# Differential attention: one factor per row in the combination, the first normalisation moved into the head's norm

**Profiler page.** How to read it: one execution, slowest core, us unless ns; L and a number is a source line. 1 busy time by engine, 2 the same in 40 slices (tenths; PEclk the granted TensorE clock), 3 DMA queues, 4 the chain that set the end, 5 groups by cost and what they waited for, 6 DMA issues and landing times.

```text
span 1320.8 us, 17867 instructions
## 1 busy us (share of the span) xinstructions
PE 1236.2 (94%) x6557; PEld 993.6 (75%) x6557; DVE 779.0 (59%) x1096; ACT 509.4 (39%) x780; POOL 386.3 (29%) x262
## 2 busy tenths in 40 slices
PE   4967999899999999999999989898999999999995
PEld 2726888788888887888788767576788888878883
DVE  7677777868965444242964777866754444442323
ACT  3353453344433343142333455545253343342311
POOL 4950100234644233000204352500234444440001
PEclk9988999889998999999999999989899999999997
DMA  7578544245843223322133222211022222223311
GB/s 296 196 320 196 192 191 191 96 160 188 290 158 117 74 96 107 117 96 96 49 124 96 80 65 79 65 64 64 33 96 95 95 95 95 95 98 125 102 58 64
DMA packets 26697, 162.21 MB, mean 123 GB/s; under 512 B 4496, under 2 KB 4816, under 8 KB 8400
## 3 DMA queue, kind: packets, MB, share of 16 engines
q1 hardware_dynamic: 25632, 161.15, 34.7%
q10 hardware_dynamic: 1008, 0.28, 0.1%
HBM read 152.76 MB, written 2.10 MB: 117 GB/s over the span
## 4 chain that ended last, share of the span: by engine, by line
PE 75%; DVE 9%; issue 3%; ACT 2%; POOL 0%; DVEq 0%; ACTq 0%
PE psum L1743 16%; PE psum L1745 16%; PE psum L1744 16%; PE psum L1866 6%; PE psum L1868 5%; PE psum L1867 5%; PE psum L1946 1%; PE psum L1921 1%; PE psum L1906 1%; PE psum L1907 1%; PE psum L1908 1%; PE psum L1610 1%; DVE stat L1460 1%; DVE wlo L1182 1%; PE psum L1792 1%
## 5 line engine op out<-in xcount | busy, mean ns | idle before, releaser
L1743 PE MATMUL psum<-hhi,whi 128*128 128x512 f32 x960 | 382.4, 398 | 1.9 <-DVE hlo L1323 1.4
L1745 PE MATMUL psum<-hhi,wlo 128*128 128x512 f32 x960 | 376.5, 392 | 0.0
L1744 PE MATMUL psum<-hlo,whi 128*128 128x512 f32 x960 | 376.3, 392 | 0.0
L1182 DVE TENSOR_TENSOR wlo<-raw,whi 128x2048 fp32r<-128x2048 f32 x81 | 194.5, 2402 | 177.4 <-ACT whi L682 177.4
L682 ACT ACTIVATE whi<-raw 128x2048 fp32r<-128x2048 f32 x80 | 153.1, 1914 | 164.4 <-PE psum L1868 146.1
L536 POOL TENSOR_TENSOR ca<-ca,cb 128x512 f32<-128x512 f32 x44 | 141.9, 3226 | 247.9 <-ACT ca L791 247.9
L1743 PEld LDWEIGHTS psum<-hhi,whi 128*128 128x128 f32 x960 | 181.9, 190 | 42.5 <-issue 2.3
L1745 PEld LDWEIGHTS psum<-hhi,wlo 128*128 128x128 f32 x960 | 181.6, 189 | 38.9
L1744 PEld LDWEIGHTS psum<-hlo,whi 128*128 128x128 f32 x960 | 182.0, 190 | 35.9
L1351 DVE SCALAR_TENSOR_TENSOR ca<-psum,convp,ca 128x511 f32<-128x511 f32 x44 | 33.0, 749 | 218.5 <-ACT ca L787 218.5
L1866 PE MATMUL psum<-ghi,whi 128*128 128x512 f32 x352 | 137.2, 390 | 1.5 <-DVE wlo L1182 1.5
(11 more groups left out here) (335 smaller groups left out, 1674.0 us busy)
## 6 DMA issues: line engine op xcount, KB each, us to landing
raw<-in_units SPq DMA_DIRECT2D x92, 1024.0 KB, 4.8
ada_raw<-in_ada_w SPq DMA_DIRECT2D x24, 1024.0 KB, 8.0
ada_ring<-in_ada_w SPq DMA_DIRECT2D x24, 1024.0 KB, 4.7
qk_sw<-ca SPq DMA_DIRECT2D x32, 128.0 KB, 2.3
u<-in_x_blocks SPq DMA_DIRECT2D x1, 2048.0 KB, 7.8
x<-in_x_t SPq DMA_DIRECT2D x1, 2048.0 KB, 8.5
out_t<-x SPq DMA_DIRECT2D x8, 256.0 KB, 2.0
bc_par<-in_s_bc SPq DMA_DIRECT2D x1, 1024.0 KB, 5.4
```

The costliest lines, as they stand in the source:

```text
L1182: TT(wlo[:, s, :], raw[:, s, :], whi[:, s, :].bitcast(F32), ALU.subtract).then_inc(split_lo, 1)
L1743: M(out, w_hi, hi[:, k, :], start=(k == 0), stop=False)
L1744: M(out, w_hi, lo[:, k, :], start=False, stop=False)
L1745: return M(out, w_lo, hi[:, k, :], start=False, stop=(k == KT - 1))
```

**Starting point.**

| | before |
|---|---|
| time, median of 3 runs | 1324.6 us (1319.28 to 1325.88) |
| profiled execution: its own time / its span | 1322.58 us / 1320.8 us |
| TensorE (PE) busy over the span | 1236.2 us, 94% |
| VectorE (DVE) busy | 779.0 us, 59% |
| ScalarE (ACT) busy | 509.4 us, 39% |
| GpSimd (POOL) busy | 386.3 us, 29% |
| stretch 783 to 805 us, about one head: PE / DVE / POOL busy | 20.23 / 17.39 / 9.17 us of 22 |
| stretch 862 to 884 us, the last head's attention: PE / DVE / POOL busy | 22.00 / 15.72 / 1.27 us of 22 |

**Task.**

```python
        s = jnp.einsum("bqhcd,bkhcd->bhcqk", q[:, q0:kend], k[:, :kend]).astype(f32)
        ...
        p = jax.nn.softmax(jnp.where(mask, s, -jnp.inf), axis=-1)
        attn = (p[:, :, 0] - lam * p[:, :, 1]).astype(v.dtype)
        outs.append(jnp.einsum("bhqk,bkhe->bqhe", attn, v[:, :kend]))
    o = jnp.concatenate(outs, axis=1)
    o = rms_norm(o, subln_g) * (1.0 - lambda_init)
```

**Change tried.** The first component is no longer divided by its row sum when the two are combined. The second component gets one factor per row, -lambda times the first sum over the second, and one operation adds it to the raw first component. The factor left out, the reciprocal of the first sum, is kept for each row (`rec`, two heads deep) and multiplied in the norm: twice into the sum of squares, once into the norm's factor. The norm has 16 steps in place of 13.

```diff
+        rec = sb("rec", [P, 2, 2, QT])
...
-                nc.vector.reciprocal(st[:, 6:8], st[:, 4:6]).then_inc(att_step, 1)
+                nc.vector.reciprocal(rec[:, s, :, qt], st[:, 4:6]).then_inc(att_step, 1)
                 dve.wait_ge(att_step, 8 * h + (2 * qt + 1))
-                TS(prob[:, pb, 1, 0:width], prob[:, pb, 1, 0:width], st[:, 7:8], col[:, 6:7],
+                TS(st[:, 6:7], rec[:, s, 1, qt:qt + 1], st[:, 4:5], col[:, 6:7],
                    ALU.mult, ALU.mult).then_inc(att_step, 1)
                 dve.wait_ge(att_step, 8 * h + (2 * qt + 2))
...
-                STT(att[:, pb, 0:width], prob[:, pb, 0, 0:width], st[:, 6:7],
-                    prob[:, pb, 1, 0:width], ALU.mult, ALU.add).then_inc(att_ready, 1)
+                STT(att[:, pb, 0:width], prob[:, pb, 1, 0:width], st[:, 6:7],
+                    prob[:, pb, 0, 0:width], ALU.mult, ALU.add).then_inc(att_ready, 1)
...
                 lk(nc.vector.tensor_reduce(v, sq[:, 0, :].rearrange("p (t e) -> p t e", t=QT), AXX, ALU.add))
+                lk(TT(v, v, rec[:, s, 0, :], ALU.mult))
+                lk(TT(v, v, rec[:, s, 0, :], ALU.mult))
                 lk(TS(v, v, 1.0 / P, EPS, ALU.mult, ALU.add))
...
                     lk(STT(d, t, 1.5, d, ALU.add, ALU.mult))
                     if i == 0:
                         yield
+                lk(TT(d, d, rec[:, s, 0, :], ALU.mult))
```

More of the change, by code:

```diff
@@ L72 @@
 ROUND = 1.5 * 2.0 ** 23
-HEAD_STEPS = 13
+HEAD_STEPS = 16
 RSQRT_MAGIC = float(0x5F3759DF)
@@ L1461, in row_max, with combine @@
                                         negate=True).then_inc(nmax_ready, 1)
-            def combine(h, qt):
+            def combine(h, s, qt):
                 pb, width = qt % 2, (qt + 1) * P
@@ L1474, in combine, with head_norm @@
                     dve.wait_ge(attt_psum, 4 * h + (qt - 1))
-                STT(att[:, pb, 0:width], prob[:, pb, 0, 0:width], st[:, 6:7],
-                    prob[:, pb, 1, 0:width], ALU.mult, ALU.add).then_inc(att_ready, 1)
-            def head_norm(h):
+                STT(att[:, pb, 0:width], prob[:, pb, 1, 0:width], st[:, 6:7],
+                    prob[:, pb, 0, 0:width], ALU.mult, ALU.add).then_inc(att_ready, 1)
+            def head_norm(h, s):
                 k = [0]
@@ L1520, in head @@
                 a_ = h - 2
-                norm = iter(()) if first else head_norm(a_ - 1)
+                norm = iter(()) if first else head_norm(a_ - 1, 1 - s)
                 row_max(a_, 0)
-                combine(a_, 0)
+                combine(a_, s, 0)
                 row_max(a_, 1)
                 next(norm, None)
-                combine(a_, 1)
+                combine(a_, s, 1)
                 row_max(a_, 2)
@@ L1532, in head @@
                 next(norm, None)
-                combine(a_, 2)
+                combine(a_, s, 2)
                 row_max(a_, 3)
@@ L1539, in head @@
                     split(1)
-                combine(a_, 3)
+                combine(a_, s, 3)
             half_low(1, 1, 0)
@@ L1559, in _ @@
             head(HEADS + 1, 1, None, split=spare_low)
-            for _ in head_norm(HEADS - 1):
+            for _ in head_norm(HEADS - 1, 1):
                 pass
```

**Estimate beforehand.** The prediction took TensorE's wait, once in each head, for the second query tile's `att` as the narrow place. Five heads' delay of 7 us added to 1324.6 us gave 1331.6 us, range 1324 to 1338.

**After the run.** Slower: a run takes 0.86% more time than it did.

| | before | changed |
|---|---|---|
| time, median of 4 runs | 1324.37 us (1319.28 to 1325.88) | 1334.29 us (1331.34 to 1336.77) |
| ratio to the kernel before | 1 | 1.0086, 95% interval 1.0067 to 1.0105 |
| span of the profiled execution | 1320.8 us | 1329.5 us |
| TensorE's mean granted clock | 0.970 | 0.961 |
| VectorE busy | 779.0 us | 776.6 us |

The account below looks back on a forecast made before the run.

Parts of the forecast that it names:

- TensorE waits for the second tile's `att`: Attention stage, once in each head: TensorE stands 1.20 us until VectorE has written the second query tile's `att`.
- Beside GpSimd the number of VectorE's operations counts, not their width, so two more steps push the norm back by about 2.4 us: First part of the head's norm: VectorE and GpSimd alternate single operations, so two added products delay `att` about 2.4 us.
- The new one-column product would wait as the wide one did: Combination in each tile: the one-column product replacing the 256-column one (1.05 us) waits as long beside GpSimd.
- `att` is 1.4 us later, once GpSimd has ended: Second tile: GpSimd's row ends at 790.93, then `att` runs free, ending near 791.2, 1.4 us later; TensorE waits it out.
- Five heads at 1.4 us give 7 us: Attention stage: the later `att` also shifts the next row maximum; over five heads the kernel loses 7 us.
- The wide products saved in other tiles give nothing: Other tiles: the wide products removed lie where TensorE doesn't wait, so they save nothing.
- The third product, late in the norm, costs nothing: Late in the norm: such an operation takes 0.15 us while TensorE has other work.
- The way to the other side that was named: New small operations don't wait for GpSimd, 1.05 us falls under 0.2, TensorE's wait shrinks about half a microsecond per head: 1321 us.

**Why the prediction was right in direction and short in size.**

The main cause is where the two products into the norm's sum of squares were put: ahead of the second tile's `att`, while GpSimd runs its rotary products. Put alone into the kernel before, as products by ones, they took it from 1321.67 to 1331.22 us; left out of the changed kernel, its time fell to 1315.20 us, below the kernel before. They cost twice: in the head that was followed step by step TensorE's transposition of that `att` (its turn) came 1.16 us later, and the work behind the longer wait took 1.00 us more, as TensorE's granted clock fell.

- **TensorE waits for the second tile's `att`.** It held: that wait grew from 1.20 to 2.36 us in this head, and the two products alone made it 2.77 us.
- **Beside GpSimd the number of VectorE's operations counts, not their width, so two more steps push the norm back by about 2.4 us.** It held for the norm: its steps ended 2.47 us later behind the row maximum. Four columns took 1.19 to 1.22 us beside GpSimd, and 0.17 us where GpSimd paused within such a stretch. The Trainium skill, on the page "SBUF — State Buffer", section "Who interferes with whom", says that an operation of VectorE with two inputs in SBUF contends with GpSimd's reads for a shared port, and that whichever came first holds it for its whole instruction. The trace agrees for the products of two tiles (1.22 us), and shows a reciprocal with one input untouched (0.17 us).
- **The new one-column product would wait as the wide one did.** This step failed: it took 0.27 us in the middle of GpSimd's work, where the wide product had taken 1.05 us. The mistake was to carry the slowness of the four-column steps over to one column.
- **`att` is 1.4 us later, once GpSimd has ended.** The delay was 1.16 us: from the row maximum to the turn 7.07 us became 8.23 us. Of the 2.47 us that the norm came later, the narrow product gave back 0.78 us and `att` itself 0.53 us (0.84 us in place of 1.37 us). `att` did end just behind GpSimd's row of products, as the prediction has it (0.28 us behind); but that row ended 7.89 us behind the row maximum, where it had ended 8.16 us behind it in the kernel before, and that is the difference from 1.4 us.
- **Five heads at 1.4 us give 7 us.** This is the term that was mis-sized. Four heads became 2.1 us longer each (86.07 to 94.57 us for the four) and the fifth 1.31 us. The delay of 1.16 us is only about half of what a head lost; what was left out is TensorE's clock. Behind the wait of 2.36 us the granted clock fell to a mean of 0.68, and the stretch from the turn to the fourth tile's row maximum took 5.39 us in place of 4.39 us. With matmuls that only fill the wait, the clock stayed at 1.00 and the stretch took 4.39 us, though `att` came no earlier; in the four heads together that gave 3.3 us.
- **The wide products saved in other tiles give nothing.** Nearly so: the first two heads got 0.77 us shorter together. In the four heads the product saved in the second tile did count; without the two early products the changed kernel is 0.5% faster than the one before.
- **The third product, late in the norm, costs nothing.** It took 0.16 us where it stands, and from the end of the seventh head to the end of the kernel the time was 0.03 us longer.

The sum was short by about 3 us, and the measured 1334.29 us still lies inside the range given. That it came so near is in part luck: a delay put 0.2 us too long in each head stood against a clock that was put at nothing and cost 1.00 us. The way to the other side that was named needed small operations that don't wait for GpSimd. That is true of the one-column product, which was half of it, and not of the two products in the norm.

**What to carry to other kernels.**

Before a small operation is added to VectorE, look in the trace at what its neighbours of the same form cost in that very place: beside GpSimd a product of four columns cost 1.2 us and a one-column factor 0.27 us, where a product of 256 columns had cost 1.05 us. The price there belongs to the form and the place and can't be worked out from the width; a form that has no like in the trace has an open price. Replacing a wide operation by a narrow one paid (0.5% with the early products left out), and moving its share into a chain ahead of a waited-for result took it back and more. A wait that the trace shows on TensorE can have a second price when it grows: read the granted clock of the stretch behind it, here and wherever the same trace already has a longer wait.

**What the runs showed of the hardware that wasn't expected.**

In the third to sixth head, TensorE's granted clock fell behind a wait that had grown from about 1.2 to 2.4 us: from the second tile's row maximum to its turn TensorE was busy for 5.87 of 7.07 us with a clock of 1.00 afterwards, and for 5.87 of 8.23 us with a mean of 0.68 afterwards, between the levels of 2.4 and 1.2 GHz. With 1.60 us of matmuls in the same wait it was busy for 7.31 of 8.27 us, and the clock stayed at 1.00.

The kernel before had such a place already, which the prediction left out of account. In its seventh head TensorE waited 2.96 us for the second tile's `att`, and up to the fourth tile's row maximum the mean granted clock was 0.63 (the turn, then the stretch behind it as above):

```profile
854.36 0.44 PE L1937 MATMUL psum<-ident,att 128*128 128x128 f32 x2 [2.96 <-DVE att L1475]
```

```profile
854.36:860.37 6.01, 4.74 (x18) 2.89 (x18) 3.83 (x8) 2.45 (x6) 1.08 (x1) 0.63 0.02 4
```

The length of that one wait doesn't settle it alone. With the two early products left out, the seventh head's wait was 1.71 us and the clock behind it still fell to a mean of 0.67; in the changed kernel with matmuls filling the wait in the four heads before, it was 1.72 us there and the clock stayed at 1.00.

A scalar operation of VectorE on one column with two operands per row took 0.27 us both in GpSimd's busiest stretch and where GpSimd stood still (272 to 275 ns in all 32 cases), while scalar operations on four columns went from 0.17 to 1.2 us there. Why one column is spared, these runs don't show.
